# Moving the turned MLP hidden blocks from SBUF to SBUF, and one slab's shift of the work around the move

### What is the reference?

```python
hn = rmsnorm(h, ffn_norm_g[layer])
h = h + jnp.square(jax.nn.relu(hn @ ffn_w1[layer])) @ ffn_w2[layer]
```

### Which lines change?

The HBM tensor goes. Instead of four stores of 128 KB and a load of 512 KB, SyncE issues sixteen SBUF-to-SBUF DMAs of 32 partitions x 256 elements, four after the loads of each of slabs 1 to 4 of a block (before: two stores after slabs 2 and 3 each, the load after slab 5). It waits for `rows_turned` at slab 1 instead of slab 2, and no longer for the stores. ScalarE makes `hid_hi` after slab 3 instead of 5, and squares after slab 4 instead of 3. VectorE makes `hid_lo` after slab 4 as before, and turns the rows after slabs 5 and 6 instead of 4 and 5.

```diff
--- before.py
+++ after.py
@@ -301,8 +301,6 @@
         buffers = (early, dict(q=q_mem[:], qT=q_memT[:], prob=late_heads[:, :, 0:4, :], probT=late_heads[:, :, 4:8, :]))
         final_gain = memV[:].rearrange("p a b n -> p (a b n)")
 
-        turned_out = nc.dram_tensor("turned_out", (2, P, 4, 2 * HD), F32, kind="Internal").ap()
-
         late_mem_hi, late_mem_lo = late_mem[:, 0], late_mem[:, 1]
         late_mem_raw = h[:, 1].rearrange("p (k t) -> p k t", k=8)
         late_k = memKT[:, 1].rearrange("p (m x) t -> p m (x t)", m=2)
@@ -425,26 +423,23 @@
                     with sp.Fori(0, 3) as it:
                         for j in range(2):
                             for s in up(it * 2 + (2 + j)):
-                                move_hidden(it * 4 + (2 * block_of(layer, half, j) + 1), it, half, layer, j, s)
+                                if 1 <= s < 5:
+                                    move_hidden(block_of(layer, half, j) + it * 2, half, j, s - 1)
                     for s in down(0):
-                        move_hidden(2 * block_of(layer, half, 6 + s // 8) + 1, 3, half, layer, s // 8, s % 8)
+                        if 1 <= s % 8 < 5:
+                            move_hidden(block_of(layer, half, 6 + s // 8), half, s // 8, s % 8 - 1)
                     with sp.Fori(0, 3) as i:
                         finish(down(i + 1))
 
-            def move_hidden(n, it, half, layer, j, s):
-
-                if s == 2:
-                    sp.wait_ge(sem("rows_turned"), n + 1)
-                if s in (2, 3):
-                    turned = xn_late[:, 0, j * 2 * NB:(j + 1) * 2 * NB].rearrange("p (a y) -> p a y", a=4)
-                    by_square = turned_out[j].rearrange("(a q) b y -> q a b y", a=4)
-                    for b in (2 * s - 4, 2 * s - 3):
-                        sp.dma_start(by_square[:, :, b], turned[32 * b:32 * b + 32]).then_inc(sem(f"turned_out{half}{j}"), 16)
-                if s == 5:
-                    sp.wait_ge(sem(f"turned_out{half}{j}"), it * 64 + (256 * layer + 64))
-                    sp.dma_start(xn_late[:, 1, j * 2 * NB:(j + 1) * 2 * NB], turned_out[j].rearrange("p b y -> p (b y)")
-                                 ).then_inc(sem(f"hidden_moved{half}{j}"), 16)
-
+            def move_hidden(n, half, j, part):
+
+                if part == 0:
+                    sp.wait_ge(sem("rows_turned"), 2 * n + 2)
+                a = part
+                turned, moved = (xn_late[:, m, j * 2 * NB:(j + 1) * 2 * NB].rearrange("p (c y) -> p c y", c=4) for m in range(2))
+                for b in range(4):
+                    dst, src = moved[32 * a:32 * a + 32, b], turned[32 * b:32 * b + 32, a]
+                    sp.dma_start(dst, src).then_inc(sem(f"hidden_moved{half}{j}"), 16)
 
             def load_mem_pair(p):
                 sp.dma_start(mem_cols[:, 2 * p:2 * p + 2],
@@ -1459,13 +1454,13 @@
                         for m in range(2):
                             rows = banks[2 * ((R_FFN[layer] + j) % 2) + m][:].rearrange("p (f c) -> p f c", f=4)
                             free_result(act.activation(up_rows[:, j, :, m, :], rows, ACT.Relu, scale=rstd[:, 0, m:m + 1]), m)
-                    if s == 5 and before is not None:
+                    if s == 3 and before is not None:
                         it, j = before
-                        act.wait_ge(sem(f"hidden_moved{half}{j}"), it * 16 + (64 * layer + 16))
+                        act.wait_ge(sem(f"hidden_moved{half}{j}"), it * 256 + (1024 * layer + 256))
                         tiles = hid_hi[:, bass.ds(it * 8 + 4 * j, 4), :].rearrange("p f (m b i) -> p m f b i", m=2, b=4)
                         for m in range(2):
                             act.activation(tiles[:, m], hidden_T[:, j, m], ACT.Copy).then_inc(sem("hidden_hi"), 1)
-                    if s == 3 and last is not None:
+                    if s == 4 and last is not None:
                         it, j = last
                         for m in range(2):
                             act.wait_ge(result_drained[m], it * 2 + (half * 12 + R_FFN[layer] + j + 3))
@@ -2152,9 +2147,9 @@
                             dve.wait_ge(sem("hidden_hi"), it * 4 + (2 * block_of(layer, half, j) + m + 1))
                             dve.tensor_tensor(low[:, m], hidden_T[:, j, m], high[:, m].bitcast(F32), ALU.subtract
                                               ).then_inc(sem("hidden_split"), 1)
-                    if s in (4, 5) and last is not None:
+                    if s in (5, 6) and last is not None:
                         it, j = last
-                        m = s - 4
+                        m = s - 5
                         dve.wait_ge(sem("squared"), it * 4 + (2 * block_of(layer, half, j) + m + 1))
                         dve.transpose(turned_rows[:, j, :, m], up_rows[:, j, :, m, :].rearrange("p f (a i) -> p f a i", a=4)).then_inc(sem("rows_turned"), 1)
```

### What did one profiled run look like?

How to read it: one execution, slowest core, us unless ns; L and a number is a source line. 1 busy time by engine, 2 the same in 40 slices (tenths; PEclk the granted TensorE clock), 3 DMA queues, 4 the chain that set the end, 5 groups by cost and what they waited for, 6 DMA issues and landing times.

```text
span 2326.8 us, 32521 instructions
## 1 busy us (share of the span) xinstructions
PE 2283.5 (98%) x10629; PEld 1893.0 (81%) x10629; DVE 1430.7 (61%) x2449; ACT 1267.0 (54%) x2303; POOL 41.6 (2%) x58
## 2 busy tenths in 40 slices
PE   9999999999999999999999999999999999999998
PEld 7888888889887778887778888888777888878787
DVE  6678798796755555555555556566555555555555
ACT  6566475564555544455554555555555444555544
POOL 0010100000000000000000000000000000000000
PEclk9999999999999999999999999999999999999999
DMA  9655464563577766677766675566777666777665
GB/s 332 181 159 154 119 176 132 140 184 105 172 225 220 237 204 193 195 211 233 222 215 194 187 213 156 169 191 200 222 228 225 206 194 194 217 227 236 209 193 176
DMA packets 255593, 456.38 MB, mean 196 GB/s; under 512 B 30444, under 2 KB 48749, under 8 KB 255341
## 3 DMA queue, kind: packets, MB, share of 16 engines
q1 hardware_dynamic: 254749, 453.71, 64.8%
q10 hardware_dynamic: 720, 1.06, 0.1%
HBM read 435.78 MB, written 18.87 MB: 195 GB/s over the span
## 4 chain that ended last, share of the span: by engine, by line
PE 81%; DMA 8%; DVE 5%; ACT 2%; issue 2%; SPq 1%; DVEq 0%; POOL 0%; ACTq 0%; POOLq 0%
PE pair L577 25%; PE pair L579 25%; PE pair L578 25%; DMA xn_late<-turned_out 7%; PE aux L770 3%; PE aux L588 2%; DVE w_lo L1596 2%; ACT hid_hi L1467 1%; DVE hid_lo L2153 1%; SPq L399 1%; DVE r L1923 1%; DMA raw<-in_mem_w_kv 1%; PE aux L817 0%; DVE xn_late L2159 0%; DVE attnT L1917 0%
## 5 line engine op out<-in xcount | busy, mean ns | idle before, releaser
L1596 DVE TENSOR_TENSOR w_lo<-raw,w_hi 128x512 fp32r<-128x512 f32 x1536 | 1018.3, 691 | 636.0 <-ACT w_hi L1068 633.8
L1068 ACT ACTIVATE w_hi<-raw 128x512 fp32r<-128x512 f32 x1536 | 936.8, 631 | 783.8 <-DMA raw<-in_ffn_w 624.4
L577 PE MATMUL pair<-w_hi,xT 128*128 128x512 f32 x1984 | 785.3, 396 | 25.0 <-DVE w_lo L1596 23.5
L579 PE MATMUL pair<-w_hi,xT 128*128 128x512 f32 x1984 | 773.2, 390 | 0.0
L578 PE MATMUL pair<-w_lo,xT 128*128 128x512 f32 x1984 | 772.6, 389 | 0.0
L577 PEld LDWEIGHTS pair<-w_hi,xT 128*128 128x128 f32 x1984 | 372.6, 188 | 113.5 <-DVE w_lo L1596 34.2
L579 PEld LDWEIGHTS pair<-w_hi,xT 128*128 128x128 f32 x1984 | 372.4, 188 | 78.9
L578 PEld LDWEIGHTS pair<-w_lo,xT 128*128 128x128 f32 x1984 | 372.9, 188 | 73.6
L577 PE MATMUL pair<-w_hi,hid_hi 128*128 128x512 f32 x1012 | 395.2, 391 | 8.1 <-DVE w_lo L1596 8.1
L578 PE MATMUL pair<-w_lo,hid_hi 128*128 128x512 f32 x1012 | 393.8, 389 | 0.0
L579 PE MATMUL pair<-w_hi,hid_lo 128*128 128x512 f32 x1012 | 393.8, 389 | 0.0
(11 more groups left out here) (250 smaller groups left out, 1107.9 us busy)
## 6 DMA issues: line engine op xcount, KB each, us to landing
raw<-in_ffn_w SPq DMA_DIRECT2D x1024, 256.0 KB, 3.2
raw<-in_dn_w_in SPq DMA_DIRECT2D x208, 256.0 KB, 2.9
raw<-in_tok_w_out SPq DMA_DIRECT2D x128, 256.0 KB, 3.1
raw<-in_gm_w_in SPq DMA_DIRECT2D x112, 256.0 KB, 2.9
raw<-in_mem_w_kv SPq DMA_DIRECT2D x64, 256.0 KB, 3.2
turned_out<-xn_late SPq DMA_DIRECT2D x128, 128.0 KB, 3.2
xn_late<-turned_out SPq DMA_DIRECT2D x32, 512.0 KB, 5.2
r<-in_mem_columns SPq DMA_DIRECT2D x8, 256.0 KB, 5.7
```

The costliest lines, as they stand in the source:

```text
L577: pe.matmul(acc, act_hi[:, kt, tokens], w_hi[:, slot], start=start, stop=False)
L579: mm = pe.matmul(acc, act_lo[:, kt, tokens], w_hi[:, slot], start=False, stop=last and k == 1)
L1068: act.activation(w_hi[:, slot], raw[:, slot], ACT.Copy).then_inc(hi_ready, 1)
L1596: dve.tensor_tensor(w_lo[:, slot], raw[:, slot], w_hi[:, slot].bitcast(F32), ALU.subtract).then_inc(tiles_split, 1)
```

### How long did it take before?

| | |
|---|---|
| time, median of 3 (range) | 2329.54 us (2328.7 to 2332.1) |
| the profiled execution: its time, its span | 2328.7 us, 2326.8 us |
| TensorE matmul busy | 98% of the span |
| VectorE, ScalarE busy | 61%, 54% |
| granted TensorE clock | 0.999 |
| DMA, mean over the span | 196 GB/s; queue q1 64.8% of 16 engines |
| chain that ended last | TensorE 81%, DMA 8% (of which `xn_late<-turned_out` 7%), VectorE 5% |
| one piece of the chain that is one matmul of 512 columns | 0.23 us |

### Did it help?

Slower: a run takes 1.3% more time than it did.

| | before | after |
|---|---|---|
| time, median | 2330.8 us | 2359.8 us (2356.4 to 2366.5) |
| ratio to before, 95% interval | | 1.0129 [1.0102, 1.0155] |
| span of the profiled execution | 2326.8 us | 2363.0 us |
| granted TensorE clock | 0.999 | 0.995 |
| HBM written | 18.87 MB | 2.10 MB |

What follows compares the result with a forecast made beforehand. TensorE was taken to bound the kernel, with 32.5 us of stops for w_lo to win. Of 28 us put on the moves, 24 were to go: 2329.5 - 24 = 2305.5 us, range 2298 to 2323.

Steps and rivals of the forecast that it cites:

- four moves and two loads in a slab are about 2.4 of 2.7 us: On SyncE: the DMA issues of one slab fit its time, so weight loads slip only by some tenths of a us.
- the ring has room: At the weight loads: room for their slip and for a wait for turned rows about 3 us sooner.
- The price of an issue, 0.42 us: On SyncE: each small DMA of a move takes about 0.42 us to issue, four after slab 4's tiles are freed.
- The landing: At the move's small DMAs: an estimated 3 us to landing; the 5.2 us load and its wait for stores go.
- The stops, forecast at 0.88 us a move: On TensorE, waiting for w_lo: the 32 moves' stops total 28 us, of which 24 are taken away.
- The new places: On ScalarE and VectorE: hid_hi starts about 8 us into the block, slab 5's first w_lo ends near 13.3, wanted at 13.7.
- The way to the other side: On SyncE or the queues: small DMAs cost clearly over 0.42 us, slab 4's splits late, blocks 1 us longer, 2360 us; slower 0.10.

### Why was the prediction wrong?

The forecast was 24 us faster than 2329.5 (2305.5 us, range 2298 to 2323, 0.85 for faster). It came out 29 us slower (2359.8 against 2330.8 us, ratio 1.0129).

**The main cause is SyncE's time for issues.** The change put 16 small DMAs in place of 5 on the engine that also issues every weight load, four between the loads of each of four slabs. An SBUF-to-SBUF DMA of 32 partitions holds SyncE for 0.59 us (median), and a slab's two loads and four moves take 3.6 to 3.7 us where TensorE uses a slab up in 2.72 us. The last DMA of a move is therefore late, ScalarE waits 4.1 us for it ahead of slab 4's split, and TensorE stands 1.5 us in the block shown. With the same bytes, rows and places, but 4 issues in a block, the kernel took 2289.0 us; with 8, 2289.6; with 12, 2292.6 (these three leave the squares on their own partitions, so they do not give the reference's output). With the very same 16 DMAs, crossing partitions, issued by GpSimd it took 2296.0 us. So neither bytes, nor small rows, nor the crossing, nor the number of transfers was the cost: it was that so many were issued from SyncE's queue.

The Trainium skill lists such a limit under "Perfetto Trace Analysis", What "DMA-bound" means: the issuing engine's sequencer can be the limit, with its track solid DMA slices, and what a slice shows is descriptor generation and not data movement. The trace agrees for four of a block's eight slabs: there SyncE's DMA rows follow each other without a wait, with 0.7 of 3.66 us between them, while the data of the last DMA lands 1.8 us after its issue ends.

**The step that failed: "four moves and two loads in a slab are about 2.4 of 2.7 us ... the ring has room".** The price of an issue, 0.42 us, was read from one row of another kind of DMA, the 512 KB load from HBM. The four new DMAs took 0.51 to 0.59 us each, 2.27 us where the forecast had 1.7. The time between the instructions, which the forecast left out, came to 0.7 us a slab. So 2.4 us became 3.66. Either term alone would have made about 3.0 or 3.1 us, and the kernel with 12 issues, which took 3.0 us a slab, lost only 3 us against the one with 4. The error changed which side of a threshold the slab lay on, and with it the sign. The ring did have room for late weight loads with the new places, as forecast; what had no room was the move itself, whose last part is issued at the end of SyncE's lag and which ScalarE waits for in program order.

**The landing: forecast right.** The 5.2 us load and the wait for the stores went away, and the small DMAs landed in 2.3 us against an estimated 3. With SyncE keeping up, the stops of the kernel before go away: with 4 issues TensorE's waits for `w_lo` fell from 32.5 to 2.7 us, and with 4 issues and the old places of ScalarE's and VectorE's work to 4.2. The squares come sooner for two reasons, a shorter landing and a last issue that no longer waits for stores and stands one slab earlier; no run parts the two.

**The stops, forecast at 0.88 us a move, were too small.** The distance from move to move is 22.97 us on average before and 21.73 with four issues, so a stop cost 1.2 us. The view of waits counts from the modelled end of a matmul (0.39 us long, while starts lie 0.23 apart), and so hides 0.16 us or more of each stop. The idle time before the weight load, 1.30 us in the block shown, was nearer. What could be won was 41 us (2330.4 to 2289.0), not 28.

**The new places: forecast as part of the gain, shown to be none.** With 4 issues the old places of ScalarE's and VectorE's work gave 2289.8 us, the new ones 2289.0. With 16 issues on SyncE the old places gave 2413.0 and the new ones 2359.8: the new places, taken together, matter only as a shield against a late move.

**The way to the other side was named, and its price came out in part by luck**: DMAs that cost SyncE clearly more than 0.42 us, slab 4's split held up behind `hid_hi`, each block 1 us longer, 2360 us. The usual distance from move to move grew by only 0.66 us (median, 22.98 to 23.64). The mean grew by 1.2 us, because some stops were longer and the clock fell behind them, which the forecast did not have. It had a chance of 0.10 because 0.42 us was taken as measured. At 2.4 of 2.7 us, a margin of 12% resting on one borrowed row, it deserved several times that.

**The clock adds some.** The mean granted clock fell from 0.999 to 0.995. Where TensorE had stood 2.4 us it went to its lower level for some microseconds (matmuls 0.43 instead of 0.23 us apart). In the run of old places with 16 issues it was 0.987, with stops up to 4.1 us. In the changed kernel 44 matmuls ran at the lower level, some 9 us at 0.20 us each; that is an estimate from the trace, and no run takes the clock away alone. It follows from the stops: with 4 issues in a block no matmul of the MLPs ran at the lower level.

### What carries over to other kernels?

Count the issues of the queue that feeds the bottleneck as work with a budget: the time of all its DMA instructions in one period against the bottleneck's period, with the price of an issue of the same kind (memory to memory, behind another DMA or alone) and the gaps between them, which here were 0.7 of 3.66 us. Below the budget further issues are free (4 and 8 a block, 2289 us), just above it the slack hides them (12, 2293 us), and beyond it they set the pace (16, 2360 us). If a move needs many small DMAs, put them on an idle engine's queue (here 64 us less, with the same output) before rearranging the compute engines around it. Fewer and wider ones save as much where the data allow it; the kernels with 4 and 8 show the time and not a way to do this move, as they do not cross partitions.

### What did the runs show of the hardware that was not expected?

- The issue of an SBUF-to-SBUF DMA cost SyncE more behind another one: the first of a run took 0.51 to 0.52 us with 32 partitions and 0.47 with 64, those right behind it 0.58 to 0.59 with either. One alone with 128 partitions took 0.47 (medians where there are many). Fewer partitions add at most some 0.05 us, the place in the run 0.07 to 0.12. Bytes did not set the price: the 128 KB of 128 partitions cost less than the 32 KB of 32, and a weight load from HBM of 256 KB 0.33 us (median).
- A row of GpSimd's issue of the 32-partition DMA lasted 0.50 us, less than SyncE's 0.59, and the DMA landed in 2.9 us instead of 2.3.
